# Two weight slabs to a transfer in a ring of four slots

### What does this kernel compute?

```python
def sqrelu_mlp(h, w1, w2):
    a = jnp.square(jax.nn.relu(h @ w1))
    return a @ w2

def fox_attention(hn, wq, wo, k, v, cum_log_f):
    """Forgetting attention: logit[t,s] = q_t.k_s/sqrt(d) + F_t - F_s, s <= t."""
    ...
        s = jnp.einsum('bhqd,bhkd->bhqk', qb, k).astype(jnp.float32)
        s = s + fq[..., None] - cum_log_f[:, :, None, :]
    ...
```

### What was edited?

One transfer brings two neighbouring slabs into two neighbouring slots, 1 MB, and counts on one semaphore for each pair of slots. The load of slabs n and n+1 waits until both slots are free, that is, for the low part of slab n-3. In the stage of the forgetting attention, where the loop is written out, the copies of forget rows stand at the same places between the loads, but an odd slab has no load and no wait of its own any more. The last slab, 368, is loaded alone.

```diff
-        s_raw = [sem(f"raw_full{i}") for i in range(RAW)]
+        s_raw = [sem(f"raw_full{i}") for i in range(RAW // 2)]
...
-            def load(slot, slab, full):
-                sp.dma_start(raw[:, slot, :], a["w"][bass.ds(slab, 1), :, :].rearrange("a p n -> (a p) n")).then_inc(full, 16)
+            def load_two(slot, slab, full):
+                sp.dma_start(raw[:, slot:slot + 2, :], a["w"][bass.ds(slab, 2), :, :].rearrange("a p n -> p a n")).then_inc(full, 16)
...
-            for s in range(RAW):
-                load(s, s, s_raw[s])
+            for s in range(0, RAW, 2):
+                load_two(s, s, s_raw[s // 2])
...
-                    for s in range(RAW):
-
-                        sp.wait_ge(s_lo, it * RAW + (s + 1 - RAW))
-                        load(s, it * RAW + s, s_raw[s])
+                    for s in range(0, RAW, 2):
+
+                        sp.wait_ge(s_lo, it * RAW + (s + 2 - RAW))
+                        load_two(s, it * RAW + s, s_raw[s // 2])
...
             for n in range(first, last):
-                sp.wait_ge(s_lo, n - RAW + 1)
-                load(n % RAW, n, s_raw[n % RAW])
+                if n % 2 == 0:
+                    sp.wait_ge(s_lo, n - RAW + 2)
+                    load_two(n % RAW, n, s_raw[n % RAW // 2])
                 pair, j = divmod(n - qkv0 - 6, 3)
                 if 1 <= pair < HEADS // 2 and j < 2:
                     forget_rows(pair, j)
...
-                load(n % RAW, n, s_raw[n % RAW])
+                sp.dma_start(raw[:, n % RAW, :], a["w"][bass.ds(n, 1), :, :].rearrange("a p n -> (a p) n")).then_inc(s_raw[n % RAW // 2], 16)
...
-                act.wait_ge(s_raw[r], sl.raw_full(2))
+                act.wait_ge(s_raw[r // 2], sl.raw_full(2))
```

### What did one profiled run look like?

The page is one execution under the profiler, slowest core; times in us unless marked ns, Lnnn a source line. Parts: engine busy times, 40 slices in busy tenths (PEclk is TensorE's granted clock), DMA queues, the critical chain, the costliest instruction groups (busy, mean ns, idle before and its releaser), DMA issues.

```text
span 2426.5 us, 29824 instructions
## 1 busy us (share of the span) xinstructions
PE 2303.7 (95%) x10710; PEld 1907.5 (79%) x10710; DVE 1414.9 (58%) x2002; ACT 914.1 (38%) x1368; POOL 200.5 (8%) x152
## 2 busy tenths in 40 slices
PE   2779999999899999999999999999999999999999
PEld 2668788888688877888877788878888788788887
DVE  7855554455688865454447668773445657654443
ACT  3223332222467633222245535553434443322221
POOL 5502200001200040000020000001000002100000
PEclk7959999999899999999999999999999999999999
DMA  2352222222212122222322222122234222222222
GB/s 116 48 131 91 95 96 95 97 100 95 75 62 64 60 70 96 95 95 95 100 82 78 78 70 70 61 70 96 96 102 131 78 70 96 91 101 95 95 95 87
DMA packets 77173, 213.70 MB, mean 88 GB/s; under 512 B 18320, under 2 KB 26768, under 8 KB 76688
## 3 DMA queue, kind: packets, MB, share of 16 engines
q1 hardware_dynamic: 70880, 205.14, 26.1%
q10 hardware_dynamic: 6192, 7.19, 0.9%
HBM read 203.78 MB, written 4.19 MB: 86 GB/s over the span
## 4 chain that ended last, share of the span: by engine, by line
PE 86%; DVE 4%; ACT 3%; POOL 2%; DMA 1%; SPq 1%; issue 1%; ACTq 0%; DVEq 0%; POOLq 0%
PE lin L424 26%; PE lin L426 26%; PE lin L425 26%; SPq L338 1%; PE tr L592 1%; DVE w_lo L1237 1%; PE tr L714 1%; ACT w_hi L850 1%; POOL ssm_cl L1869 1%; POOL tmp_c L1868 1%; POOL ssm_cl L1867 1%; DMA cols<-cols 1%; PE sc L578 1%; DMA ssm_mt<-ssm_kp 0%; PE tr L769 0%
## 5 line engine op out<-in xcount | busy, mean ns | idle before, releaser
L850 ACT ACTIVATE w_hi<-w_raw 128x1024 fp32r<-128x1024 f32 x369 | 390.8, 1059 | 1028.3 <-PE lin L426 1024.7
L424 PE MATMUL lin<-x_hi,w_hi 128*128 128x512 f32 x1472 | 595.1, 404 | 8.0 <-DVE w_lo L1237 6.2
L426 PE MATMUL lin<-x_hi,w_lo 128*128 128x512 f32 x1472 | 575.6, 391 | 0.0
L425 PE MATMUL lin<-x_lo,w_hi 128*128 128x512 f32 x1472 | 575.4, 391 | 0.0
L1237 DVE TENSOR_TENSOR w_lo<-w_raw,w_hi 128x1024 fp32r<-128x1024 f32 x369 | 467.8, 1268 | 104.3 <-ACT w_hi L850 102.0
L424 PEld LDWEIGHTS lin<-x_hi,w_hi 128*128 128x128 f32 x1472 | 278.0, 189 | 75.8 <-issue 9.4
L425 PEld LDWEIGHTS lin<-x_lo,w_hi 128*128 128x128 f32 x1472 | 278.1, 189 | 65.3 <-issue 9.7
L426 PEld LDWEIGHTS lin<-x_hi,w_lo 128*128 128x128 f32 x1472 | 277.6, 189 | 59.1
L424 PE MATMUL lin<-q_hi,w_hi 128*128 128x512 f32 x688 | 270.6, 393 | 8.8 <-DVE q_lo L1242 6.5
L425 PE MATMUL lin<-q_lo,w_hi 128*128 128x512 f32 x688 | 269.8, 392 | 0.0
L426 PE MATMUL lin<-q_hi,w_lo 128*128 128x512 f32 x688 | 269.5, 392 | 0.0
(11 more groups left out here) (405 smaller groups left out, 2793.9 us busy)
## 6 DMA issues: line engine op xcount, KB each, us to landing
w_raw<-w SPq DMA_DIRECT2D x369, 512.0 KB, 3.2
ssm_mt<-ssm_kp SPq DMA_DIRECT2D x64, 64.0 KB, 3.1
ssm_u<-x_a SPq DMA_DIRECT2D x1, 2048.0 KB, 10.9
resid<-x_b ACTq DMA_DIRECT2D x1, 2048.0 KB, 8.7
z_b<-z_scratch SPq DMA_DIRECT2D x4, 512.0 KB, 4.4
out<-resid SPq DMA_DIRECT2D x8, 256.0 KB, 2.1
z_scratch<-ssm_y SPq DMA_DIRECT2D x16, 64.0 KB, 2.3
z_scratch<-ssm_y ACTq DMA_DIRECT2D x16, 64.0 KB, 2.6
```

Of the source, the lines that this page charges most:

```text
L424: nc.tensor.matmul(out, WH[:, b, w], xh[:, k, 0:cols], start=(k == 0), stop=False)
L425: nc.tensor.matmul(out, WH[:, b, w], xl[:, k, 0:cols], start=False, stop=False)
L426: last = nc.tensor.matmul(out, WL[:, b, w], xh[:, k, 0:cols], start=False, stop=(k == KC - 1))
L850: nc.scalar.activation(WH[:, b, :], raw[:, r, :], ACT.Copy).then_inc(s_hi, 1)
```

### How fast was the old version?

| | |
|---|---|
| time, median of 3 (lowest, highest) | 2427.42 us (2424.2, 2429.97) |
| profiled execution: own time / span | 2428.24 us / 2426.5 us |
| granted TensorE clock, mean | 0.972 |
| busy share: TensorE matmul, VectorE, ScalarE, GpSimd | 95%, 58%, 38%, 8% |
| chain that ended last | TensorE 86%, VectorE 4%, ScalarE 3% |
| DMA, mean over the span | 88 GB/s |
| weight loads | 369 of 512 KB, 3.2 us from issue to landing |

### What did the forecast say?

TensorE was taken to bound the kernel wherever weight slabs are consumed, with loads hidden. Late forget rows before four heads, 4 times 1.1 or about 4 us, gave 2431 us, range 2424 to 2440.

### Did it help?

Change in run time: +0.25%.

The kernel became slower by 0.25%: 2433.09 us median, against 2427.6 us for the kernel before timed beside it. The ratio is 1.0025, with a 95% interval of 1.0017 to 1.0033, so 4.1 to 8.0 us. The profiled span grew from 2426.5 to 2432.2 us, by 5.7 us.

A forecast was written before the change was run, and what follows sets the result against it.

The forecast's parts named there:

- That joining loads gains nothing: Weight loads: hidden, about 9 us of slack, so halving the number of transfers gains nothing and no slab comes late.
- every slab leave one period later: Weight loads: a slab leaves three slab periods ahead of its use instead of four.
- Which heads would be late: Attention stage: first head's rows 1.1 us late in four of seven pairs; second head's rows in time in the other three.
- The landing of 1 MB: SyncE's weight queue: about 5.0 us, 3.2 us plus a third of the 5.5 us difference to a 2048 KB load.
- The tail of the rows: Attention stage, forget rows behind a 1 MB load: some 0.6 us more for the last row.
- about 4 us: Attention stage: summed loss on TensorE, 4 times 1.1 us, some 0.2% of the whole.
- formally no change but leaning slower: Whole kernel: verdict on the 2431 us forecast, with chances 0.06 faster, 0.50 same, 0.44 slower.
- The rival, rows 2 us later still: Attention stage: all seven heads delayed, 4 by 3.1 and 3 by 1.4 us, about 2444 us; no separate chance.
- The order of the queue: Queue shared with the weights: forget rows stand behind 1 MB, the last landing near 711.9, 1.1 us late.

### Why was the prediction right: the mechanism held, each wait was sized a sixth short?

**The main cause.** The change made the kernel 0.25% slower because small row copies, four for each head, share SyncE's queue with the weights. With loads joined in pairs, those of four heads are issued one split later and behind 1 MB, and TensorE wants them 4.5 us after that load's issue, so it idles for them ahead of one head's scores in four of the seven pairs of heads: 1.11 to 1.19 us each, 4.6 us together, 5.26 us from the first to the last pair's scores. With these copies put ahead of the joint wait, and all weights still 1 MB at a time, the kernel took 2425.69 us, 0.9996 of the time before.

**That joining loads gains nothing** held. The split waits for TensorE 305 times before and after (1024.7 and 1025.4 us), and no load of a slab appears among its waits, though a load lands in 4.9 instead of 3.2 us. (The forecast let every slab leave one period later; by the program that holds for the even slabs alone.) The Trainium skill, "DMA: Bandwidth & Descriptors", section "Bandwidth", gives the rule to batch transfers to 1 MiB or more, from transfers issued by GpSimd. This trace agrees in direction for SyncE's transfers, 1 MB in 4.9 us being 214 GB/s and 512 KB in 3.2 us 164 GB/s from issue to landing, and shows why it is worth nothing here: bandwidth was not what anything waited for.

**Which heads would be late** held. The forecast was four first heads late and three second heads in time. The trace has exactly four waits, all before a first head's scores; where the second head's rows are the late ones, its scores still follow the first head's by 7.66 us, as before the change.

**The landing of 1 MB** was estimated at 5.0 us, from 512 KB in 3.2 us and a load of 2 MB in 8.7 us, and measured 4.9 us. That was in part luck. The profile before has a second load of 2 MB, issued by SyncE as the weights are:

```profile
ssm_u<-x_a SPq DMA_DIRECT2D x1, 2048.0 KB, 10.9
```

By this one the same estimate would have given 5.8 us, and waits of 1.9 us each.

**The tail of the rows is the term that was too small.** The forecast let the last row land 0.6 us after the load, for which it gave no row, 5.6 us after the load's issue, and made that 1.1 us late for each head. For the first late head the last row, issued at 683.64, landed at 687.0, some 0.8 us behind the load (681.34 plus 4.9), and the scores started at 687.13, 5.79 us after the load's issue. Over four heads 5.26 us is 1.31 us each. The forecast's "about 4 us" is low by 1.3 us: 0.9 us in the four waits, and 0.4 us by rounding the sum of 4.4 down.

**The forecast as a whole.** The measured 2433.09 us lies inside 2424 to 2440 and 2.1 us above the 2431 forecast. The loss of 0.25% is clear of noise (0.17 to 0.33%) and small, which is what "formally no change but leaning slower" said; the chances, 0.50 for the same and 0.44 for slower, left the direction more open than the sum, which had only losses in it. The rival, rows 2 us later still, would have given 2444 us, outside the forecast's own range; the rows came about 0.2 us later than forecast.

**The order of the queue.** That the rows land only after the load ahead of them was assumed in the forecast. It is now shown in two ways. The rows behind 1 MB land 4.2 and 3.5 us after their issue (medians of the first and the last two of each four), and in the kernel before, behind 512 KB, 2.7 and 2.1 us:

```profile
fox_qb<-f_rows SPq DMA_DIRECT2D x28, 2.0 KB, 2.7
fox_kb<-f_rows SPq DMA_DIRECT2D x28, 2.0 KB, 2.1
```

Issued just as late but ahead of the load, with nothing before them, they land after 1.7 us and cost nothing (2427.68 us, 1.0006). The Trainium skill, "DMA: Bandwidth & Descriptors", section "Queues, rings and completion order", says that on each DMA engine the descriptors of a queue are consumed in ring order; the landing times agree.

**Both halves are needed.** Late with nothing ahead: 2427.68 us. Late behind 512 KB: 2427.47 us, no wait. Early, though behind 1 MB: 2425.69 us, no wait. Late behind two transfers of 512 KB: 2429.68 us, with waits of 0.6 to 0.7 us. Late behind one transfer of 1 MB: 2433.09 us, with waits of 1.1 to 1.2 us.

### What carries over to other kernels?

Before weights are joined into larger transfers, list what else is issued on the same queue and when its reader wants it: the weights may have many microseconds to spare while a 2 KB copy behind them has almost none. Joining also joins the waits, so whatever stands between two loads in program order moves with them; small, urgent copies belong ahead of the wait for the load. Where no engine waits for a load, a better rate of transfer buys nothing.

### What was not expected of the hardware?

The same 1 MB took longer as one transfer than as two of 512 KB issued one behind the other: 4.9 us from issue to landing against 4.5 us from the first issue to the second landing, for the first late head. TensorE's four waits behind it were 4.6 against 2.7 us together. It was expected the other way round, since the second issue takes SyncE some 0.4 us more. The cause was not tried.
